# Pooling mixer as two TensorE products, another order of keys and values, and block choice on 32 partitions

## The diff under test

The pooling mixer is turned round: the product with the weights comes first, with tokens on partitions and without the norm scale. ScalarE and VectorE take the product out of PSUM in turn and scale each token (a partition there) by its norm factor. A second product with a constant band matrix over tokens (window mean less the token itself) gives the mixer's output with channels on partitions again; narrow products add what crosses a border of 128 tokens. The shifted adds are gone, the squares for the next norm are added on VectorE, and the last down round of layer 0 runs like the others, in three token tiles.

At the start the weights of the keys are loaded first, behind two pieces of tokens, and then those of the values; most constants are loaded later. The keys of chunks 0 and 1 are made ahead of their values, the page sums are spread over chunks 2 to 7 and the queries, and the float32 copies of the values have two buffers instead of one. The choice of the sample's blocks has 32 rows (head, token) on 32 partitions in place of 4 rows with 8 heads side by side; it and the first gate come after the first score tiles, and the constants of the attention are set by GpSimd.

```diff
-PASSES = (((((512, 275), (787, 275)), FIRST), (((0, 512),), AGAIN)),
-          ((((512, 258), (770, 258)), FIRST), (((0, 256),), AGAIN), (((256, 256),), AGAIN)))
-HALVES = (((512, 258), (770, 258)), ((0, 512),))
-GMIX = (7, 9, 10, 11, 12, 13, 14, 15)
-VMIX = (0, 1, 2, 3, 4, 5, 6, 8)
+PASSES = ((((512, 258), (770, 258)), FIRST), (((0, 256),), AGAIN), (((256, 256),), AGAIN))
+POOLT = [(1024, 4), (0, 512), (512, 512)]
+NX = NTL + NPH
+ZBANK = (6, 7, 0, 1, 2, 3, 5) + (6, 7, 5) * 10
...
+    SEQ = [("k", c, i) for c in range(2) for i in range(8)]
+    SEQ += [("v", c, 2 * tt + half) for c in range(2) for half in range(2) for tt in range(4)]
+    for c in range(2, NCK):
+        for i in range(8):
+            SEQ += [("k", c, i), ("v", c, i)]
+    POS = {tile_: n for n, tile_ in enumerate(SEQ)}
+    VALUES = [tile_[1:] for tile_ in SEQ if tile_[0] == "v"]
+    PLACE = {}
+    for t in range(28):
+        PLACE.setdefault(divmod(16 + t * 12 // 7, 8), []).append(t)
+
+    def page_buffer(t):
+        return t % 2 if t < 28 else 2 + t % 2
...
-                    PE.matmul(PS[6][:, :], onesf[:, :], SQA[:, 0:512], start=True, stop=True).then_inc(*nmb.up(c))
-                if i % 2:
-                    pages(c * 4 + i // 2)
+            if (kind, i) == (("k", 1) if c < 2 else ("v", 0)):
+                PE.wait_ge(*sqd_v.at(c))
+                if c > 0:
+                    PE.wait_ge(*lc_s.at(c - 1))
+                PE.matmul(PS[6][:, :], onesf[:, :], SQA[:, 0:512], start=True, stop=True).then_inc(*nmb.up(c))
+            if (kind, i) == (("k", 3) if c < 2 else ("k", 1)):
+                PE.wait_ge(*ln_s.at(c))
+                for tt in range(4):
+                    ins = PE.matmul(PS[6][:, tt:tt + 1], SQA[:, tt * 128:(tt + 1) * 128], onesf[:, 0:1], start=True, stop=True)
+                ins.then_inc(*nmc.up(c))
+            if kind == "v" and c >= 2:
+                for t in PLACE.get((c, i), ()):
+                    pages(t)
...
+            PE.wait_ge(*dq_v.at("Qz"))
             for h in range(8):
-                ins = PE.matmul(ps[0:NS, h * 64:(h + 1) * 64], QsT[:, h, :], kmS[:, h, :], start=True, stop=True)
+                ins = PE.matmul(ps[0:32, 0:64], Qz[:, h * 32:(h + 1) * 32], kmS[:, h, :], start=(h == 0), stop=(h == 7))
...
-        norm_pass("pool", 1, ((0, 512),), 15, (("pool", 0, 1),))
-
-        def pool_group(half, g):
+
+        owner = {0: res_v.at("down", 0, 3, 14, 2), 1: res_v.at("down", 0, 3, 14, 2), 2: res_v.at("down", 0, 3, 14, 2),
+                 3: res_v.at("down", 0, 3, 15, 2), 4: res_v.at("down", 0, 3, 15, 2), 5: res_v.at("down", 0, 3, 15, 2),
+                 6: lb_s.at("ffn0", 2), 7: lb_s.at("ffn0", 1)}
+
+        def mixed(g, tiles):
             wt, signal = SLOT["pool", g]
-            if half == 0:
-                PE.wait_ge(*signal.at("pool", g))
-            for ch in range(4 * g, 4 * g + 4):
-                PE.wait_ge(*pl_v.at("dT", half, ch))
-            d = (dTb, dTa)[half]
+            for tt in tiles:
+                z = 9 * g + tt
+                if tt == 0:
+                    PE.wait_ge(*signal.at("pool", g))
+                    PE.wait_ge(*hx_s.at("pool", 4 * g + 3))
+                PE.wait_ge(*owner[ZBANK[z]])
+                n = 128 if tt < 8 else NX
+                for ic in range(4):
+                    ch = 4 * g + ic
+                    lhs = hT(ch)[:, tt * 128:(tt + 1) * 128] if tt < 8 else hbx[:, ch, :]
+                    ins = PE.matmul(PS[ZBANK[z]][0:n, :], lhs, wt[:, ic * 4:(ic + 1) * 4, :].rearrange("p a b -> p (a b)"), start=(ic == 0), stop=(ic == 3))
+                ins.then_inc(*z_mm.up(z))
+                owner[ZBANK[z]] = z_v.at(z) if z % 2 else z_s.at(z)
+
+        def norm_columns():
+            PE.wait_ge(*ac_v.at("pool", NCH - 1))
+            PE.wait_ge(*owner[4])
+            for tt in range(8):
+                PE.matmul(PS[4][:, 128 + tt:129 + tt], acb[:, tt * 128:(tt + 1) * 128], onesf[:, 0:1], start=True, stop=True)
+            PE.matmul(PS[4][0:NTL, 136:137], acb[:, NOWN:NT], onesf[:, 0:1], start=True, stop=True)
+            PE.matmul(PS[4][:, 140:159], onesf[:, :], acb[:, 1009:1028], start=True, stop=True).then_inc(*nb_mm.up("pool"))
+            owner[4] = lb_s.at("pool")
+
+        def pooled(g):
+            PE.wait_ge(*z_v.at(9 * g + 7 + g % 2))
+            PE.wait_ge(*z_s.at(9 * g + 8 - g % 2))
+            zt = ZT[g % 2]
+            PE.wait_ge(*owner[4])
             for o4 in range(4):
-                oc = g * 4 + o4
-                for t, (c0, n) in enumerate(HALVES[half]):
-                    event = ("pl", half, oc, t)
-                    PE.wait_ge(*res_v.at(*AFTER[event]))
-                    for ic in range(4):
-                        ins = PE.matmul(PS[BANK[event]][:, 0:n], wt[:, ic * 4 + o4, :], d[:, g * 4 + ic, t * 258:t * 258 + n], start=(ic == 0), stop=(ic == 3))
-                    ins.then_inc(*pj.up(*event))
-
-        pool_group(0, 0)
-        pool_group(0, 1)
-        norm_squares(0, range(0, 4))
-        pool_group(0, 2)
-        norm_squares(0, range(4, 8))
-        pool_group(0, 3)
-        norm_squares(0, range(8, 12))
-        pool_group(1, 0)
-        norm_squares(0, range(12, 16))
-        pool_group(1, 1)
-        norm_squares(1, range(0, 4))
-        pool_group(1, 2)
-        norm_squares(1, range(4, 8))
-        pool_group(1, 3)
-        norm_squares(1, range(8, 12))
+                ins = PE.matmul(PS[4][:, o4 * 4:o4 * 4 + 4], zt[0:NX, 8, o4 * 128:(o4 + 1) * 128], BS[0:NX, g, 4, 0:4], start=True, stop=True)
+            ins.then_inc(*pj.up("pools", g))
+            owner[4] = res_v.at("pool", 4 * g + 3, 0)
+            for o4 in range(4):
+                oc = 4 * g + o4
+                of = lambda tt: zt[:, tt, o4 * 128:(o4 + 1) * 128]
+                ofx = zt[0:NX, 8, o4 * 128:(o4 + 1) * 128]
+                for half in range(2):
+                    b = oc % 2 * 2 + half
+                    PE.wait_ge(*owner[b])
+                    for tt in range(4):
+                        PE.matmul(PS[b][:, tt * 128:(tt + 1) * 128], of(4 * half + tt), BM[:, g, 1 if half == 0 and tt == 0 else 0, :], start=(tt == 0), stop=False)
+                    for tt in range(1, 4):
+                        PE.matmul(PS[b][:, tt * 128:tt * 128 + 16], of(4 * half + tt - 1), BS[:, g, 0, :], start=False, stop=False)
+                    if half == 0:
+                        PE.matmul(PS[b][:, 0:16], of(0), BS[:, g, 1, :], start=False, stop=False)
+                    PE.matmul(PS[b][:, 0:16], ofx, BS[0:NX, g, 2 + half, :], start=False, stop=True).then_inc(*pj.up("pool", oc, half + 1))
+                    owner[b] = res_v.at("pool", oc, half + 1)
+
+        mixed(0, range(7))
+        norm_columns()
+        PE.wait_ge(*pm_ld.at("xm"))
+        mixed(0, range(7, 9))
+        mixed(1, range(9))
+        pooled(0)
+        mixed(2, range(9))
+        pooled(1)
+        mixed(3, range(9))
+        pooled(2)
+        pooled(3)
         feed_forward(1, TOK1)
+        last_down()
...
+            if c >= 6:
+                if j >= 50:
+                    S.wait_ge(*vo_out[j % 2].at(j - 2))
+                S.activation(OVF[j % 2][:, :], PS[bank_of(n)][:, :], AF.Copy, scale=sc).then_inc(*vof_s.up(j))
...
+        def mixed(g):
+            for tt in range(9):
+                z = 9 * g + tt
+                if z % 2 == 0:
+                    n = 128 if tt < 8 else NX
+                    S.wait_ge(*z_mm.at(z))
+                    if g >= 2:
+                        S.wait_ge(*pj.at("pool", 4 * g - 5, 2))
+                    S.wait_ge(*(rb_s.at("pool", "own") if tt < 8 else pl_v.at("rx")))
+                    S.activation(ZT[g % 2][0:n, tt, :], PS[ZBANK[z]][0:n, :], AF.Copy, scale=rT[0:n, tt:tt + 1]).then_inc(*z_s.up(z))
+
+        def pooled(g):
+            for oc in range(4 * g, 4 * g + 4):
+                S.wait_ge(*res_v.at("pool", oc, 2))
+                S.activation(hT(oc)[:, 0:1028], xT(oc)[:, 0:1028], AF.Copy, scale=gall[:, 3, oc:oc + 1]).then_inc(*hx_s.up("ffn1", oc))
+                if oc > 0:
+                    S.wait_ge(*ac_v.at("ffn1", oc - 1))
+                S.activation(sqb[:, 0:1028], xT(oc)[:, 0:1028], AF.Square).then_inc(*sb_s.up("ffn1", oc))
+
+        mixed(0)
...
+            V.tensor_copy(G4[:, :], PS[FB["rows",]][0:32, 0:64]).then_inc(*fl_v.up("rows"))
             V.wait_ge(*fl_v.at("rows"))
-            for h in range(8):
-                ins = V.max(t8[:, h, :], G4[:, h, :])
-            ins.then_inc(*ig_v.up("max"))
+            V.max(t8[:, :], G4[:, :]).then_inc(*ig_v.up("max"))
             V.wait_ge(*ig_v.at("max"))
-            for h in range(8):
-                ins = V.max_index(i8[:, h, :], t8[:, h, :], G4[:, h, :])
-            ins.then_inc(*ig_v.up("idx"))
+            V.max_index(i8[:, :], t8[:, :], G4[:, :]).then_inc(*ig_v.up("idx"))
...
-        def mix_here(half, ch):
-            n = (546, 527)[half]
-            if done:
```

(147 more changed lines are left out.)

581 lines of the change are left out of this document (250 added, 331 removed).

## The computation

```python
def even_mixer(...):              # layer 0: block-sparse attention and short convolution
    proj = h @ w_in               # q, k, v, gate_b, gate_c, x_conv
    ...
    # gate = q . mean key of each 256-token block; top 3 blocks and the own one are attended

def odd_mixer(h, pos, pool_hist, w_pool, pool_scale):        # layer 1
    ext = jnp.concatenate([pool_hist, h], axis=1)
    ...
    for g, w in enumerate((2, 4, 8, 16)):     # 4 groups of 512 channels
        ...
        d = (end[..., sl] - start) / cnt - hf[..., sl]       # mean of the last w tokens, less the token
        outs.append(d.astype(h.dtype) @ w_pool[g])
    out = jnp.concatenate(outs, axis=-1) * pool_scale

for layer in range(2):
    x = x + mixer(rmsnorm(x, norm_mix[layer]))
    x = x + (silu(h @ w_gate) * (h @ w_up)) @ w_down          # h = rmsnorm(x, norm_ffn[layer])
y = rmsnorm(x, norm_final)
```

## Baseline

| | |
|---|---|
| measured, three runs | median 4057.93 us (3616.79 to 4139.46) |
| the profiled execution's own time | 3618.93 us |
| its span in the profile (slowest core) | 3617.9 us |
| TensorE matmul busy | 3269.2 us (90%) |
| VectorE busy | 1685.1 us (47%) |
| ScalarE busy | 706.1 us (20%) |
| GpSimd busy | 449.6 us (12%) |
| granted TensorE clock, mean of the cores | 0.971 to 0.974 |

### Its profile

One profiled execution on the slowest core, in us unless ns is written; L12 is line 12 of the kernel. 1 busy time (PEld: TensorE's weight loads), 2 busy tenths in 40 slices (PEclk: granted clock), 3 DMA queues, 4 the chain that ended last, 5 costly groups with the idle time before them and its releaser, 6 DMA issues.

```text
span 3617.9 us, 61309 instructions; the slowest of 8 cores (3594.5 to 3617.9 us)
## 1 busy us (share of the span) xinstructions
PE 3269.2 (90%) x23116; PEld 2001.4 (55%) x23116; DVE 1685.1 (47%) x3440; ACT 706.1 (20%) x1241; POOL 449.6 (12%) x592
## 2 busy tenths in 40 slices
PE   0999989788888888999999999996399999999997
PEld 0444434344555455666666666663256666666666
DVE  1666654766566662333333333337933333333337
ACT  0222222024334444310010000012141000010013
POOL 0000000022222212000000001002510100000110
PEclk9999999899999999999999999998699999999999
DMA  9676766223333325443544435541034444544542
GB/s 179 178 192 176 193 161 160 54 68 68 68 69 74 72 51 153 71 70 64 83 75 64 84 65 81 88 79 36 3 57 71 77 77 68 84 75 72 98 80 98
DMA packets 140648, 329.04 MB, mean 91 GB/s; under 512 B 47424, under 2 KB 68676, under 8 KB 130888
## 3 DMA queue, kind: packets, MB, share of 16 engines
q0 software_dynamic: 64224, 226.52, 36.5%
q1 hardware_dynamic: 76136, 98.60, 8.3%
HBM read 505.10 MB, written 33.88 MB: 149 GB/s over the span
## 4 chain that ended last, share of the span: by engine, by line
PE 82%; DVE 8%; issue 4%; SPq 2%; ACT 2%; DMA 2%; another core or an unknown queue 0%; DVEq 0%; ACTq 0%; POOL 0%; POOLq 0%
PE ps L731 51%; PE ps L433 5%; PE ps L419 5%; PE ps L610 4%; PE ps L812 2%; PE ps L594 2%; PE ps L661 2%; SPq L1850 2%; PE ps L627 2%; PE ps L628 2%; PE ps L472 2%; DVE big L1296 2%; DMA v_own<-big 1%; DVE big L1615 1%; PE ps L761 1%
## 5 line engine op out<-in xcount | busy, mean ns | idle before, releaser
L731 PE MATMUL ps<-big 128*128 128x354 bf16 (+2 forms) x12384 | 1838.9, 311 | 4.5 <-ACT big L1051 2.4
L731 PEld LDWEIGHTS ps<-big 128*128 128x128 bf16 x12384 | 1203.7, 97 | 640.3 <-issue 6.4
L1034 ACT ACTIVATE big<-big 128x354 f32<-128x354 f32 (+2 forms) x264 | 130.0, 493 | 1564.0 <-DVE big L1546 1147.4
L1511 DVE TENSOR_TENSOR big<-ps,big 128x354 f32<-128x354 f32 (+1 forms) x336 | 175.4, 522 | 393.2 <-PE ps L731 393.2
L1296 DVE TENSOR_REDUCE big<-ps 128x2 f32<-128x512 f32 (+1 forms) x424 | 275.4, 669 | 169.0 <-PE ps L594 123.7
L1546 DVE TENSOR_TENSOR big<-ps,big 128x354 f32<-128x354 f32 (+2 forms) x264 | 137.5, 521 | 454.8 <-PE ps L731 425.9
L419 PE MATMUL ps<-big 128*128 128x512 bf16 x1024 | 241.8, 390 | 91.8 <-DVE big L1103 91.8
L1549 DVE TENSOR_TENSOR big<-ps,big 128x354 f32<-128x354 f32 (+2 forms) x264 | 137.6, 521 | 351.5 <-PE ps L731 351.5
L610 PE MATMUL ps<-big 128*128 128x512 bf16 (+1 forms) x1152 | 256.0, 322 | 32.8 <-DVE big L1324 16.5
L984 ACT ACTIVATE big<-ps 128x512 bf16<-128x512 f32 (+5 forms) x400 | 223.3, 565 | 315.0 <-PE ps L628 238.7
L433 PE MATMUL ps<-big 128*128 128x512 bf16 x1024 | 233.4, 381 | 0.0
(11 more groups left out here) (251 smaller groups left out, 2396.4 us busy)
## 6 DMA issues: line engine op xcount, KB each, us to landing
big<-w_gate POOLq DMA_DIRECT2D x88, 512.0 KB, 5.2
big<-w_up POOLq DMA_DIRECT2D x88, 512.0 KB, 5.2
big<-w_down POOLq DMA_DIRECT2D x128, 352.0 KB, 4.5
big<-x_pc SPq DMA_DIRECT2D x32, 1024.0 KB, 9.5
big<-w_cv POOLq DMA_DIRECT2D x24, 512.0 KB, 6.3
big<-x_res SPq DMA_DIRECT2D x16, 531.0 KB, 9.6
kt_scr<-big SPq DMA_DIRECT2D x64, 128.0 KB
v_scr<-big SPq DMA_DIRECT2D x64, 128.0 KB
```

Of the source, the lines that this page charges most:

```text
L731: ins = PE.matmul(PS[b][:, 0:n], wt[:, ch, :], rhs(ch)[:, c0:c0 + n], start=(ch == 0), stop=(ch == nch - 1))
L1511: V.tensor_tensor(to, PS[banks[t]][:, 0:nn], to, ALU.add).then_inc(*res_v.up(*event, oc, t))
```

## A guess before measuring

TensorE was taken to bound the kernel except in four stretches, with VectorE the bound in the pooling stage. Terms of 90 + 45 + 10 + 12 = 157 us off 3619 us gave 3462 us; predicted 3465 us, range 3425 to 3515 us.

## Measured

The kernel now needs 3.0% less time.

| | before | after |
|---|---|---|
| times compared, us | 3607.81, 3616.79 | 3499.93, 3503.53, 3507.64 |
| ratio after/before | | 0.9699, 95% interval 0.9661 to 0.9738 |
| the profiled execution's own time, us | 3618.93 | 3503.53 |
| its span (core 5, the slowest, in both), us | 3617.9 | 3502.2 |
| PE, DVE, ACT, POOL busy, us | 3269.2, 1685.1, 706.1, 449.6 | 3258.8, 1584.4, 724.4, 382.7 |

The kernel is 3.0% faster, about 109 us (0.0301 of 3612.3).

The account below looks back on a forecast made before the run.

Parts of the forecast that it names:

- the waits in the pooling stage: Pooling stage: start and end latency add only about 10 us to the engines' work, so some 160 us become about 70.
- the start: First 90 us: keys of chunk 0 begin near 40 us, keys of chunk 1 cover the value weights' load; 45 us off.
- the late stalls: Stall of 9 us at 540 to 560 us and a few like it: the second value buffer removes them, 10 us.
- What bounded the old stage: Pooling stage, 2500 to 2663.5 us: VectorE is the bound, busy 75.0 of the first 80 us and 38.3 of the next 40.
- VectorE's new work: Pooling stage: residual adds 22 us, square sums 21 us, evictions 11 us, with small ones some 57 us left on VectorE.
- The stage from it: Pooling stage: VectorE's some 57 us, TensorE's estimated 50 us and about 10 us latency give about 70 us, saving 90 us.
- the squeezed gathers: Gathers squeezed into six chunks join a DMA load already near its limit, which gives back the 45 us.
- The block choice and the later gate: Hole at 680 to 700 us, 14 us idle: the shorter block choice and later gate take about 12 us off.
- The strongest way to no gain: Gathers on a nearly full DMA give back 45 us, pooling operations waiting in turn need 140 us; end near 3590 us.

## Afterwards

### Why the prediction was right in part, and where it missed

The main cause of the outcome is the pooling part: with it alone the kernel took 3531.5 and 3535.5 us where the kernel before took 3609.9 on average, 76 of the 109 us. Of these the stage between the last down product and the first gate product gave 71.0 (157.4 to 86.4 us), and the plain last down round 6.2. I had forecast 3465 us, between 3425 and 3515. Measured were 3499.9 to 3507.6 us, ratio 0.9699 (0.9661 to 0.9738): inside the range, near its slow end. The parts forecast were 157 us, those measured 108. Two steps failed, the waits in the pooling stage and the start, and a loss in the queries was left out. Part of the miss was made good by luck: 6.2 us of the down round were in no term, and the late stalls gave 5 us more than their term.

- **What bounded the old stage: right, but not what made it so long.** I said that VectorE bounds it, with its shifted adds. Without the adds of VectorE, and with the last one alone on GpSimd, the stage fell from 157 to 112 us, and VectorE's busy time in it from 129.0 to 87.2. Of these 42 us only 16 are VectorE's own adds. The other 25 come from operations that VectorE ran while GpSimd added: a 15-column operation took 0.23 us alone and 1.06 to 1.14 us beside a GpSimd add. All such operations together lost 36.8 us in the old stage. The change gains this too, since it does away with the adds of both engines.
- **VectorE's new work: right. The stage from it: wrong.** I counted 57 us of VectorE work; it is 56.3. The step that failed is the next one, "Start and end latency add about 10 us, so the stage falls from some 160 us to about 70": it puts the waits between TensorE and VectorE at nothing. The stage took 86.4 us, 30 more than VectorE's work, and 20.2 of these 30 are VectorE's waits for the weight product. This product and its evictions run in phases between the band products and residuals, and in each phase one side waits: VectorE 20.2 us and ScalarE 17.2 us for the product, TensorE 12.3 us for their evictions. With a quarter of the product the stage fell to 72.7 us at the same 56.3 us of VectorE work. TensorE's work was 61.7 us, not the 50 I estimated, in part because of its granted clock, which was 0.78 over the stage: the 144 matmuls of the weight product took 39.9 us, and at the 0.23 us of a stretch at the full clock they would take about 33, an estimate. The stage gave 71.0 us where I had put 90.
- **The start: 45 us forecast, about 12 measured.** The failed step is that the keys of chunk 1 cover the load of the value weights. TensorE worked 38 us of the first 90, but from 65 to 115 us it stood still except for some 4 us. Key tiles leave SBUF from two buffers, and two of their 128 KB stores took 21.7 and 27.1 us behind the bulk loads; VectorE waited for the buffer and TensorE for VectorE. With eight buffers for these key tiles the first values began at 121.9 us instead of 144.1, TensorE's idle time before 155 us fell from 75.2 to 54.8 us, and the kernel took 3479.5 to 3483.2 us, 20 to 23 less. There the next wait was for a piece of tokens, which took 36.5 us. The Trainium skill, "DMA: Bandwidth & Descriptors", section "Queues, rings and completion order", says that each DMA engine takes the descriptors of one ring in order and goes round between rings in whole packets. The trace agrees in kind: the stores were issued behind four 1 MB pieces on the same queue, and beside the value weights on the other, at a DMA share of 1.05 and 1.00.
- **The late stalls: 10 us forecast for the second value buffer, 15 measured.** TensorE's idle time from 155 us to the end of keys and values fell from 22.8 to 7.6 us. The page sums were spread anew there too, and no run tells the two apart.
- **The queries: not in the sum, and they took 12.7 us longer.** I named the squeezed gathers as a risk, but for chunks 2 to 7. Four of the 32 page sums now stand in the queries. On core 5 they are about 4 us of work moved there, TensorE waits 6.5 us for their gathers (the chain has two, of 16.4 and 15.1 us), and its clock is 0.92 in place of 0.98. With all page sums moved ahead of the queries the time stayed at 3501.5 to 3504.8 us: the queries lost 10.9 us and the keys and values grew by 8.9. So their place alone isn't the cause. The likely cause is that the DMA engines were full in both places (a share of 0.98 while the queries wait for the two gathers, of 0.90 to 0.96 in the late chunks). That is argued, not shown by a run.
- **The block choice and the later gate: the size was right.** 12 us forecast, 12.0 measured from the end of the queries to the first masked score tile. No run took this part alone, so the cause isn't shown.
- **The strongest way to no gain came in part.** It named both mechanisms that cost most, the engines of the pooling stage waiting for each other in turn and the gathers on a full DMA. Their sizes were smaller: 86.4 us where it needed 140, and 12.7 us in the queries where it needed 45.

### What to carry to other kernels

Where TensorE and VectorE hand PSUM to each other in phases, the busy time of the busier engine is a lower bound only: here 56.3 us in a stage of 86.4. Add for each phase the side that waits, and take TensorE's durations at the clock that its idle phases will leave (0.78 here). When loads are reordered so that compute starts earlier, look at the first small stores on the same DMA engines: here, with two buffers, two stores cost over 20 us. Moving a load out of a stage in which the DMA share was above 0.9 moved the wait with it. And look at the spread of an operation's durations, not only at the mean: VectorE's busy time in the old stage held 36.8 us that it lost beside GpSimd.

### What the runs showed of the hardware that I had not expected

A store of 128 KB took 21.7 and 27.1 us, and, with eight buffers for the key tiles, a 1 MB piece of tokens 36.5 us, at a DMA share of about 1.0 in the first 90 us.

TensorE's clock follows the phases of the pooling stage closely. The timeline of the kernel after (start, us, engine, line, operation, shapes, count, idle before) has the same product on both sides of a wait:

```profile
2489.66 2.10 PE L844 MATMUL ps<-big 128*128 128x512 bf16 x9
2496.97 3.57 PE L844 MATMUL ps<-big 128*128 128x512 bf16 x8 [5.21 <-ACT big L1140]
```

The granted clock (the last column but two) of these two stretches is 1.00 and 0.50:

```profile
2489.00:2491.70 2.70, 2.70 (x13) 1.09 (x12) 2.48 (x5) 2.36 (x4) 0.59 (x1) 1.00 0.33 23
2497.00:2500.50 3.50, 3.50 (x9) 1.25 (x10) 0.75 (x1) 0.40 (x1) 0.00 (x0) 0.50 0.00 0
```

Before the wait of 5.2 us a matmul of 512 columns takes 0.23 us, after it 0.45 us: the two levels, 2.4 and 1.2 GHz. At the start, after TensorE had stood still for most of 20 us, the granted clock was 0.50, the lower level. The Trainium skill, "TensorE: Matmul & The Clock Gate", section "Wait — 56ns, not 53.3ns?", gives 215.7 and 426.7 ns from start to start for 512 columns at the two levels. The trace agrees: 0.23 and 0.45 us are means that hold the longer time of the last one of a row. The clock of the start, on core 5 of the kernel after:

```profile
80.00:90.00 10.00, 1.87 (x4) 0.43 (x4) 6.38 (x13) 2.11 (x2) 0.00 (x0) 0.50 1.02 215
90.00:100.00 10.00, 0.00 (x0) 0.00 (x0) 1.60 (x6) 0.00 (x0) 0.00 (x0) 0.50 0.91 208
```

In the old stage the means of tiny VectorE operations mislead. From its groups, 2460 to 2664 us of the kernel before:

```profile
L1587 DVE SCALAR_TENSOR_TENSOR big<-big,gall 128x512 f32<-128x512 f32 x16 | 12.8, 802 | 0.9
...
L1583 DVE SCALAR_TENSOR_TENSOR big<-big,gall 128x15 f32<-128x15 f32 x16 | 10.4, 653 | 0.0
...
L1584 DVE SCALAR_TENSOR_TENSOR big<-big,gall 128x4 f32<-128x4 f32 x16 | 3.4, 215 | 0.0
```

15 columns took 653 ns in the mean, 512 columns 802 and 4 columns 215. But the 653 ns are the mean of two values: 0.23 us for the 8 that began while GpSimd ran no add, and 1.06 to 1.14 us for the 8 that began during one. The 512-column form took 0.75 us 15 times and 1.62 us once, beside such an add. In the kernel before without VectorE's adds and with one GpSimd add per channel (20.8 us of GpSimd in the stage in place of 66.8) the 15-column operations fell into the same two groups, at 0.23 and 1.05 to 1.31 us. Not every operation was lengthened: the 4-column ones, which came right behind, kept their time.
